# Two of the four down products of each slab of a second MLP as seven block products instead of eight

### What is the reference?

```python
def sqrelu_mlp(h, w1, w2):
    a = jax.nn.relu(h @ w1)
    return (a * a) @ w2
...
        x = x + sqrelu_mlp(rmsnorm(x, norm_mlp[i]), mlp_w1[i], mlp_w2[i])
    return rmsnorm(x, norm_final)
```

### Which lines change?

A down product is a matrix product of 256 tokens by 1024 by 512. Two of four in each slab (`SEVEN`) are computed as a 2x2 block product with seven block products (128 tokens by 512 by 256) in place of eight. The blocks are sums of weight quarters (`S1` to `S4`, by VectorE, one after each of the first four subtractions of such a product) and of activation quarters (`DSUM`, by GpSimd). A block product has 12 matmuls of 256 columns and goes into half a bank of `TB`; VectorE adds it to an accumulator in SBUF (`ACC`), and after the last slab combines the seven accumulators into `X`. The order of a slab changes too: up, two downs of the slab before, up, two downs. The row scale of the norm is applied to the hidden activations, not to the down products, the relu and square take one VectorE and one ScalarE operation, and the high and low parts are made during the next slab's first up product. Buffers are laid out anew. The core of the diff:

```diff
+SLOT = 1152
+SEVEN = (0, 2)
+PRODUCTS = ("21*11", "22*21", "D4*12", "D1*S2", "D2*S1", "D3*S3", "11*S4")
...
+    RAWS = {"21*11": 11, "22*21": 21, "D4*12": 12}
+    SUMS = {"D1*S2": 0, "D2*S1": 1, "D3*S3": 2, "11*S4": 3}
+
+    def seven_source(tag, p):
+        return quarter(tag, RAWS[p]) if p in RAWS else as_tiles(TSUM[SUMS[p]])
...
+        def seven(tag, at, before):
+            A = [(EH[at][:, :, :], DH[at]), (EL[at][:, :, :], DL[at])]
+
+            def blocks(p):
+                name = p[0:2]
+                for E, Dv in A:
+                    if name[0] == "D":
+                        yield Dv[:, int(name[1]) - 1, :].rearrange("p (a b) -> p a b", b=128)
+                    else:
+                        i, k = int(name[0]) - 1, int(name[1]) - 1
+                        yield E[:, 4 * k:4 * k + 4, 128 * i:128 * i + 128]
+
+            for q, p in enumerate(PRODUCTS):
+                n = next(half)
+                if q % 2 == 0 and before is not None:
+                    e.wait_ge(*q_acc[before, q // 2])
+                e.wait_ge(*w_lo[n])
+                hi, lo = slot((WH, WHm), n), slot((WL, WLm), n)
+                Ah, Al = blocks(p)
+                o = TB[q // 2][:, 256 * (q % 2):256 * (q % 2) + 256]
+                for j in range(4):
+                    mm(o, Ah[:, j, :], hi[:, j, :], j == 0 and q % 2 == 0, False)
+                    mm(o, Ah[:, j, :], lo[:, j, :], False, False)
+                    m = mm(o, Al[:, j, :], hi[:, j, :], False, j == 3)
+                m.then_inc(*w_read.up(n))
+                step(STEPS[tag])
...
+        def second_mlp():
+            before = None
+            for s in range(9):
+                for i in range(2):
+                    if s == 0 and i == 0:
+                        gemm("m1u00", A3h, A3l, a_ready("m1"), soon=lambda: rows("m1", TB[0]), at=4)
+                    elif s < 8:
+                        gemm(f"m1u{s}{i}", A3h, A3l)
+                    if s == 0:
+                        continue
+                    at = s // 8
+                    if i == 0:
+                        e.wait_ge(*m_l[1, s - 1, 1])
+                        e.wait_ge(*d_l[s - 1, 1])
+                    for k in (2 * i, 2 * i + 1):
+                        tag = f"m1d{s - 1}{k}"
+                        if is_seven(tag):
+                            seven(tag, at, before)
+                            before = tag
+                        elif (s, k) == (8, 3):
+                            gemm_by_tokens(tag, EH[at], EL[at])
+                        else:
+                            gemm(tag, EH[at], EL[at])
...
             c, h = halves[n]
-            N = chunks[c][1][1]
-            if h == 0 or c < NR:
-                e.wait_ge(*(w_first[c]["c"] if c < NR and h == 0 else w_in[c % NR][c]))
+            if h in PRODUCTS:
+                tag = tag_of[c]
+                if h in SUMS:
+                    e.wait_ge(*t_sum[tag, SUMS[h]])
+                else:
+                    e.wait_ge(*w_in[(c + RAWS[h] // 20) % NR][c + RAWS[h] // 20])
+                src = seven_source(tag, h)
+            else:
+                N = chunks[c][1][1]
+                if h == 0 or c < NR:
+                    e.wait_ge(*(w_first[c]["c"] if c < NR and h == 0 else w_in[c % NR][c]))
+                src = RAW[:, c % NR, h * 2 * N:(h + 1) * 2 * N]
             if n >= RS:
-                e.wait_ge(*w_read[n - RS])
-            copy(WH[:, n % RS, 0:2 * N], RAW[:, c % NR, h * 2 * N:(h + 1) * 2 * N]).then_inc(*w_hi.up(n))
+                e.wait_ge(*w_read[n - RS + (RING2 <= n < RING2 + RS - 1)])
+            copy(slot((WH, WHm), n), src).then_inc(*w_hi.up(n))
...
+        def second_mlp():
+            for s in range(9):
+                for nb in range(2):
+                    if s < 8:
+                        tag = f"m1u{s}{nb}"
+                        if s and not nb:
+                            beside(second_highs(s - 1))
+                        gemm(tag)
+                        for i in range(2):
+                            k = 4 * nb + 2 * i
+                            e.wait_ge(*ev_d[tag, i])
+                            if s:
+                                e.wait_ge(*m_l[1, s - 1, nb])
+                                e.wait_ge(*d_sum[s - 1, 1])
+                            fn(HS[:, k:k + 2, :], pairs(RM[i][:, :]), ACT.Square).then_inc(*m_sq.up((s, k // 2)))
...
+                    for k in (2 * nb, 2 * nb + 1):
+                        tag = f"m1d{s - 1}{k}"
+                        gemm(tag)
...
             c, h = halves[n]
-            N = chunks[c][1][1]
-            hi = WH[:, n % RS, 0:2 * N].bitcast(F32)
+            if h in PRODUCTS:
+                src = seven_source(tag_of[c], h)
+            else:
+                N = chunks[c][1][1]
+                src = RAW[:, c % NR, h * 2 * N:(h + 1) * 2 * N]
             e.wait_ge(*w_hi[n])
-            tt(WL[:, n % RS, 0:2 * N], RAW[:, c % NR, h * 2 * N:(h + 1) * 2 * N], hi, ALU.subtract).then_inc(*w_lo.up(n))
-
-        def gemm(tag, soon=None):
-            for h in range(SHAPE[tag][0] // 2):
+            tt(slot((WL, WLm), n), src, slot((WH, WHm), n).bitcast(F32), ALU.subtract).then_inc(*w_lo.up(n))
+            if h in PRODUCTS[0:4]:
+                weight_sum(tag_of[c], PRODUCTS.index(h))
+
+        def weight_sum(tag, j):
+            c = first_chunk[tag]
+            b11, b12, b21, b22 = (quarter(tag, b) for b in (11, 12, 21, 22))
+            S1, S2, S3, S4 = (as_tiles(TSUM[j]) for j in (1, 0, 2, 3))
+            if j == 0:
+                e.wait_ge(*w_in[(c + 1) % NR][c + 1])
+            elif j == 2:
+                e.wait_ge(*w_read[last_half("gg3")])
+                e.wait_ge(*t_sum[tag, 1])
+            elif j == 3:
+                e.wait_ge(*t_sum[tag, 2])
+            out, x, y = ((S2, b21, b22), (S1, b12, b22), (S3, S1, b21), (S4, S3, b11))[j]
+            tt(out, x, y, ALU.add).then_inc(*t_sum.up((tag, j)))
+
+        def gemm(tag, soon=None, at=2):
+            for h in range(units(tag)):
                 n = next(half)
                 while split[0] < min(n + RS, limit[0]):
                     split_next()
-                if soon is not None and h == 2:
+                if soon is not None and h == at:
                     soon()
                 step(STEPS[tag])
+
+        def seven(tag, k, first, sums):
+            for h, p in enumerate(PRODUCTS):
+                n = next(half)
+                while split[0] < min(n + RS, limit[0]):
+                    split_next()
+                if h in (2, 4, 6) and not first:
+                    add_products(tag, k, h // 2 - 1)
+                step(STEPS[tag])
+            if not first:
+                add_products(tag, k, 3)
+            if sums:
+                add_blocks(tag, k)
...
+        def add_products(tag, k, b):
+            w = 256 if b == 3 else 512
+            v = ACC[:, SEVEN.index(k), 512 * b:512 * b + w]
+            e.wait_ge(*w_read[product(tag, PRODUCTS[min(2 * b + 1, 6)])])
+            tt(v, v, TB[b][:, 0:w], ALU.add).then_inc(*q_acc.up((tag, b)))
+
+        def add_blocks(tag, k):
+            q = {p: ACC[:, SEVEN.index(k), 256 * n:256 * n + 256] for n, p in enumerate(PRODUCTS)}
+            x = [[X[:, i, 512 * k + 256 * j:512 * k + 256 * j + 256] for j in range(2)] for i in range(2)]
+            u, v = q["D3*S3"], q["D1*S2"]
+            e.wait_ge(*q_acc[tag, 3])
+            then(tt(u, u, q["22*21"], ALU.subtract))
+            tt(q["21*11"], q["21*11"], q["22*21"], ALU.add)
+            tt(q["11*S4"], q["11*S4"], u, ALU.subtract)
+            then(tt(v, v, u, ALU.add))
+            tt(q["D4*12"], v, q["D4*12"], ALU.subtract)
+            then(tt(q["11*S4"], q["11*S4"], q["D2*S1"], ALU.add))
+            then(tt(q["D2*S1"], v, q["D2*S1"], ALU.subtract))
+            tt(x[0][0], x[0][0], q["11*S4"], ALU.add)
+            tt(x[0][1], x[0][1], q["D2*S1"], ALU.add).then_inc(*ev_d.up((tag, 0)))
+            tt(x[1][0], x[1][0], q["21*11"], ALU.add)
+            tt(x[1][1], x[1][1], q["D4*12"], ALU.add).then_inc(*ev_d.up((tag, 1)))
...
+        def second_mlp(gains):
+            for s in range(9):
+                for nb in range(2):
+                    if s < 8:
+                        tag = f"m1u{s}{nb}"
+                        if s and not nb:
+                            beside(second_lows(s - 1))
+                        if s or nb:
+                            gemm(tag)
+                        else:
+                            rows_diagonal("m1")
+                            gemm(tag, soon=lambda: rows_taken("m1", TB[0]), at=5)
+                        for i in range(2):
+                            e.wait_ge(*whole_bank(tag, i))
+                            if s or nb:
+                                e.wait_ge(*m_sq[(s, i) if nb else (s - 1, 2 + i)])
+                            stt(pairs(RM[i][:, :]), pairs(G_of[tag][i][:, :]), 0.0, RB2, ALU.max, ALU.mult).then_inc(
```

(228 more changed lines are left out.)

82 lines of the change are left out of this document (42 added, 40 removed).

### What does the profiler show before the change?

The page is one execution under the profiler, slowest core; times in us unless marked ns, Lnnn a source line. Parts: engine busy times, 40 slices in busy tenths (PEclk is TensorE's granted clock), DMA queues, the critical chain, the costliest instruction groups (busy, mean ns, idle before and its releaser), DMA issues.

```text
span 2881.1 us, 46128 instructions
## 1 busy us (share of the span) xinstructions
PE 2841.2 (99%) x19454; PEld 2585.9 (90%) x19454; DVE 1848.5 (64%) x2543; ACT 1408.0 (49%) x1980; POOL 374.1 (13%) x420
## 2 busy tenths in 40 slices
PE   8999999999999999999999999989999999999998
PEld 8999988998899998999998899878889899988997
DVE  6998655776576665677665666677555555555555
ACT  5434645556555555444444445654545444444444
POOL 0000000000000000007883654122000000000000
PEclk9999999999999999999999999999999999999999
DMA  7555455552555555567776666586655555555553
GB/s 243 191 190 174 137 201 182 190 188 88 175 188 171 171 174 176 191 203 241 237 239 214 237 234 210 200 248 194 199 191 190 194 197 194 190 190 196 197 192 132
DMA packets 288047, 557.99 MB, mean 194 GB/s; under 512 B 25376, under 2 KB 35872, under 8 KB 287584
## 3 DMA queue, kind: packets, MB, share of 16 engines
q1 hardware_dynamic: 275328, 514.49, 54.3%
q0 software_dynamic: 5600, 22.78, 2.0%
q10 hardware_dynamic: 6912, 17.76, 1.8%
HBM read 530.87 MB, written 24.12 MB: 193 GB/s over the span
## 4 chain that ended last, share of the span: by engine, by line
PE 91%; DVE 4%; ACT 2%; DMA 1%; issue 1%; SPq 0%; ACTq 0%; POOL 0%; DVEq 0%
PE G L506 86%; PE T L506 3%; DVE WL L1714 1%; ACT WH L1103 1%; DVE Y L1722 1%; DMA FD<-s_k 1%; PE T L585 1%; DMA s_k<-VAR 1%; DVE XX L1714 0%; PE G L983 0%; ACT L1100 0%; ACT SC_e L1106 0%; DVE ZZ L2374 0%; DVE ST L1795 0%; DVE SC_e L1722 0%
## 5 line engine op out<-in xcount | busy, mean ns | idle before, releaser
L1714 DVE TENSOR_TENSOR WL<-RAW,WH 128x1024 fp32r<-128x1024 f32 (+1 forms) x948 | 1183.1, 1256 | 766.3 <-ACT WH L1103 756.6
L1103 ACT ACTIVATE WH<-RAW 128x1024 fp32r<-128x1024 f32 (+1 forms) x948 | 994.7, 1056 | 1027.7 <-PE G L506 1026.5
L506 PE MATMUL G<-A1h,WH 128*128 128x256 f32 (+1 forms) x2587 | 720.4, 280 | 3.1 <-DVE WL L1714 2.1
L506 PE MATMUL G<-A1l,WH 128*128 128x256 f32 x2560 | 712.9, 278 | 0.0
L506 PE MATMUL G<-A1h,WL 128*128 128x256 f32 x2560 | 711.5, 278 | 0.0
L506 PEld LDWEIGHTS G<-A1h,WH 128*128 128x128 f32 x2587 | 487.3, 189 | 7.0 <-DVE WL L1714 3.1
L506 PEld LDWEIGHTS G<-A1l,WH 128*128 128x128 f32 x2560 | 483.9, 189 | 0.4
L506 PEld LDWEIGHTS G<-A1h,WL 128*128 128x128 f32 x2560 | 482.9, 189 | 0.0
L506 PE MATMUL G<-WH,Bh 128*128 128x512 f32 x1024 | 399.3, 390 | 0.6 <-DVE WL L1714 0.6
L506 PE MATMUL G<-WH,Bl 128*128 128x512 f32 x1024 | 398.5, 389 | 0.0
L506 PE MATMUL G<-WL,Bh 128*128 128x512 f32 x1024 | 398.5, 389 | 0.0
(11 more groups left out here) (332 smaller groups left out, 3461.5 us busy)
## 6 DMA issues: line engine op xcount, KB each, us to landing
RAW<-in_mlp_w SPq DMA_DIRECT2D x256, 1024.0 KB, 5.3
RAW<-in_even_w_in SPq DMA_DIRECT2D x52, 1024.0 KB, 5.1
RAW<-in_a_w_in SPq DMA_DIRECT2D x48, 1024.0 KB, 5.2
RAW<-in_b_w_glu SPq DMA_DIRECT2D x32, 1024.0 KB, 5.2
RAW<-in_odd_w_in SPq DMA_DIRECT2D x20, 1024.0 KB, 5.1
RAW<-in_even_w_out SPq DMA_DIRECT2D x16, 1024.0 KB, 5.0
RAW<-in_odd_w_out SPq DMA_DIRECT2D x16, 1024.0 KB, 5.0
RAW<-in_a_w_out SPq DMA_DIRECT2D x16, 1024.0 KB, 5.0
```

The costliest lines, as they stand in the source:

```text
L506: return e.matmul(out, lhsT, rhs, start=start, stop=stop, skip_group_check=True)
L1103: return e.activation(out, in_, ACT.Copy, scale=scale, bias=0.0)
L1714: return e.tensor_tensor(out, a, b, op)
```

### How long did it take before?

| what | value |
|---|---|
| time, median of 3 (lowest to highest) | 2880.29 us (2875.42 to 2881.31) |
| span of the profiled execution | 2881.1 us |
| TensorE matmul busy | 2841.2 us (99%) |
| VectorE busy | 1848.5 us (64%) |
| ScalarE busy | 1408.0 us (49%) |
| GpSimd busy | 374.1 us (13%) |
| mean HBM rate over the span | 193 GB/s |

### Did it help?

Slower: a run takes 1.3% more time than it did.

The kernel became slower: 2916.27 us (median of 4 runs, 2911.09 to 2922.62) against 2880.57 us (2875.42 to 2881.31), a ratio of 1.0134 with a 95% interval of 1.0117 to 1.0151. That is 35.7 us more, clear of noise, outside the forecast range of 2875 to 2910 us and nearly three times the forecast loss of 13 us.

What follows compares the result with a forecast made beforehand. The prediction took TensorE to bound the second MLP, with weight supply against the saving: -21.8 + 30.8 + 1.2 + 3 = +13 us, so 2893 us, range 2875 to 2910.

Steps and rivals of the forecast that it cites:

- The saving: Down products in second MLP: 84 narrow matmuls (9.5 us) replace 48 wide (10.9 us), 1.36 us less, 16 times, 21.8 us.
- The steady wait: 14 of 16 seven-products: TensorE waits about 2.2 us for weight slots against 1.36 saved; +30.8 us in the sum.
- the wait of 0.35 us forecast for the seventh block: In a seven-product, VectorE's first addition of products from PSUM delays the seventh weight block by 0.35 us.
- The end: Last products: two seven-products wait about 0.6 us each (+1.2 us), and the last product's fourth slot comes 3 us late.
- The other two wait for about 0.6 us: The two of 16 seven-products outside the 14 with 2.2 us waits: about 0.6 us each, +1.2 us in the sum.
- holds up the last product's fourth slot by about 3 us: At the end, combining accumulators (some 5 us of short VectorE operations) delays the last product's fourth weight slot: +3 us.
- The way to the other side: Fourth block and sum done within three buffered products, under 0.7 us lost per product: about 2869 us; faster by over 0.2%: 0.17.

### Why was the prediction right in direction and wrong in size?

**The main cause.** TensorE saved what the columns promised and then stood for weights, because VectorE's queue now holds other work between the subtractions that feed it: 38.0 us of listed waits for the low parts of weight blocks where there were none, and some 55 us lost by the starts of matmuls, against 21.8 saved. With the weight sums left out after the first slab (a part of the computation) the kernel came to 3.6 us above the kernel before, instead of 35.7. Two places carry the loss: each seven-product of the steady part (+12.7 us over 13 of them) and the last six down products (+20.8 us).

**The saving: right.** It was said that columns alone count, so that 84 matmuls of 256 columns take 9.5 us where 48 of 512 took 10.9. Without the sums a seven-product took 9.55 to 9.75 us.

**The steady wait: right.** It was said that after an up product VectorE still owes the third sum and two evacuations, that ScalarE copies the fourth block only after its squares, and that this and the fourth sum cost about 2.2 us per seven-product against 1.36 us saved, a net loss of about 0.85 us. The trace has the chain in that order, around a seven-product that starts at 2647.04 us: the third sum from 2646.82 us, evacuations to 2649.2, squares to 2649.9, then the copy and the subtraction from 2650.88. The seven-product took 11.8 us, 0.94 us longer than the product it replaced. The fourth block cost 1.15 us and the fifth 0.93, where 0.9 each were forecast; the wait of 0.35 us forecast for the seventh block is not there. Moving the fourth block's copy ahead of the squares, and nothing else, brought it to 10.1 us and the kernel to 12.0 us above before in place of 35.7, so 23.7 us won. All of VectorE's work was still there (70.30 us busy in a slab, against 70.55), so 1.7 of the 2.3 us that a seven-product lost hung on the order alone.

**The end: the step that failed.** "The other two wait for about 0.6 us" and "holds up the last product's fourth slot by about 3 us" were the terms for the last products. With the low parts' product ahead of them, which was counted as a steady one at +0.85 us, they came to +2.3 us net in the sum; these last six down products measured +20.8. The forecast saw the cause in one place only, the combination ahead of the last slot. In the last slab there are no up products left, whose 21.9 us each let VectorE catch up, and three more things stand in its queue: the low parts of the last slab's activations (they also stand inside the seven-product before that slab, which took 14.9 us), the combination of the first seven-product's accumulators, and the output norm's multiplications, which stood there in the kernel before too, beside a VectorE with room. In a 60 us window there VectorE was busy for 58.29 us. The forecast looked at the two seven-products as if each began with an empty queue. A part of the 20.8 us, 3.5 us, is TensorE at half clock after waits: 1.3 us in the product of 14.9 us, which had no wait over 1.9 us ahead of it, and 2.2 us in the last one. With ordinary down products in the last slab the kernel came to 18.3 us above before, so 17.4 us hang on that choice. How the rest of the 20.8 us divides among low parts, combination and norm was not tried.

**The size of the last wait.** About 3 us were given to the last slot; it measured 4.65 us between matmul starts beyond the pace. It had a second price, left out of the forecast: after it, matmuls of 512 columns started 0.43 us apart instead of 0.23, for the next 11 of the 30 that were left, which is 2.2 us more. The granted clock from 2900.4 to 2907.1 us was 0.50, the level of 1.2 GHz. The Trainium skill (TensorE: Matmul & The Clock Gate, What's actually happening) says that the gate sets the clock by how busy the array has been recently and knows two levels; both levels are in the trace, 0.23 and 0.43 us.

**A term that was missed.** The first three up products of the stage took 2.2 us longer than before. The four matmuls that turn the norm's rows are 0.4 us of it; 1.7 us are one wait for a subtraction, behind the transposition of `X`. In the diff, a weight copy at the change to the new ring (`RING2`) waits for one slot more. In the trace ScalarE stood 4.5 us for its first copy there, and VectorE came to the evacuation ahead of the norm 2.5 us after the stage's start, where it had come after 0.1 us. That the ring's change is the reason is read from these two and was not tried.

**The way to the other side.** It was said that with the fourth block and sum in time, so that under 0.7 us is lost per seven-product, about 2869 us could come out. The changed order on ScalarE alone took each steady seven-product to 10.1 us, 0.6 us above what its columns ask for, but the end kept the kernel 12.0 us above before; only with ordinary down products in the last slab as well did it end below, at 2871.83 us, 0.9982 of before.

### What carries over to other kernels?

Saving matmul columns pays only if the engine that prepares operands keeps up inside each product, not on average: walk its queue slot by slot from the last moment at which the buffers are full. Then walk it again where the long products that let it catch up are missing, at the last iteration above all, and keep one-off work (combining accumulators, a last norm) off the queue that feeds the last products. The place of an operand copy relative to an evacuation in a helper engine's program can be worth as much as the arithmetic saved: here one copy moved ahead of two squares won 23.7 us, and the whole saving of columns was 21.8.

### What did the runs show of the hardware?

VectorE's subtractions stretch while GpSimd adds. Here are VectorE and GpSimd of the changed kernel around 2660 us:

```profile
2658.90 3.96 DVE L1891 TENSOR_TENSOR WLm<-RAW,WHm 128x1024 fp32r<-128x1024 f32 x2
```

```profile
2657.42 4.36 POOL L2747 TENSOR_TENSOR TSUM<-HS 128x512 f32<-128x512 f32 x2 [80.37 <-DVE WLm L1891]
```

Two subtractions take 3.96 us where two take 2.35 without GpSimd. The Trainium skill (SBUF — State Buffer, Who interferes with whom) says that a VectorE operation with two SBUF inputs and a GpSimd operation that reads SBUF exclude each other; the 1.6 us more agree with that in kind. It cost nothing in the steady part, where it falls into an ordinary down product without waits. What it cost in the last slab was not tried on its own.

TensorE's granted clock fell to half, 0.50, at 2835.4 us of the changed kernel, where it had waited for 0.9 and 1.9 us and began a third wait of 0.4 us. In the steady part, with waits of 0.9 and 0.7 us in each seven-product, the clock of the stretch from 2380 to 2825 us was 1.00.

The time ahead of the second MLP varies by itself: in the profiled executions of the four experiments, whose programs are the same up to there, the stage's first up product starts at 2162.4, 2165.9, 2167.1 and 2170.2 us, and in the changed kernel itself at 2176.2. A difference of a few us in the whole time is therefore better read from the stretch that the change touches: from that start to the end it is 707.8 us before, 744.5 after, 728.4 with the last slab ordinary, 717.7 with the copy first, 703.8 with both and 710.0 without the sums.
